# Gated linear attention: q and k computed with tokens on the partitions, then transposed to head-major tiles

## The chip, the cores and the metric

The program runs on all 8 cores of one Trainium2 chip. Each core takes one element of the batch, with all weights, and the cores don't talk to each other. The metric is device time in microseconds, of the slowest core. A core has TensorE (PE, matmuls, results in 8 PSUM banks), VectorE (DVE), ScalarE (ACT), GpSimd (POOL) and SyncE (SP); each runs its own instructions in order and waits for others on semaphores. Here POOL and SP mostly issue transfers.

## The reference

A two-layer encoder. Each layer normalises its input to h, projects it (`z = h @ w_in`), runs three branches (pooling, spatial gating, gated linear attention), and joins them through gates and an output projection. On a core there are 2048 prompt tokens and 64 sample tokens. The change is inside the third branch:

```python
log_a = jax.nn.log_sigmoid((z_lr @ wa2 + ba).astype(jnp.float32)) / GLA_NORMALIZER
# per token and head (4 heads, 128 key and 256 value columns each):
#   S_t = diag(a_t) S_{t-1} + k_t^T v_t ;  o_t = q_t S_t
# in blocks: bc = cumsum(log_a); scores = (q e^bc)(k e^-bc)^T below the diagonal
#   o = scores @ v + (q e^bc) @ S ;  S = e^bc[last] * (S + (k e^-bc)^T v)
y_c = rmsnorm(o, gla_g).reshape(B, T, D_CV) * jax.nn.silu(g_c)
```

The kernel uses blocks of 128 tokens.

## The kernel before

h lies in SBUF transposed (`hT`, 8 chunks of 128 channels by 2112 tokens, bf16). A layer runs branch A, branch B, the attention phase, its gate, the joining matmuls and the output. The attention phase goes over 17 tiles: 16 of 128 prompt tokens and one of 64 sample tokens. Its weights for z_lr, q, k and v are loaded ahead by POOL into a weight arena and released when the phase ends.

The phase is a software pipeline, written by `pipeline(stages, n)`: in step s, stage i works on tile s - i, and within a step the stages are emitted from the last to the first. Each engine executes what it gets in exactly this order. A small scheduler (`Sched`) adds the semaphore waits from readers and writers of each buffer. The stages of a tile are:

- s0: the rank-16 projection of z_lr (eight matmuls of 128 columns), copied out by ScalarE.
- s1: the decay matmul (`wa2`, fp32, 17 rows, 512 columns), and Exp and Ln on ScalarE, giving `lsb`, token-major, one column for each key channel.
- s2: the cumulative sum over tokens as four fp32 matmuls, one per head, which give channels on the partitions; two Exps (`eq`, `ek`).
- s3: q and k, head-major: 32 matmuls of 128 columns each, weights stationary, tokens moving. VectorE multiplies by `eq` and `ek` (`qtl`, `ktl`).
- s4: four transposes of `ktl` to token-major (`ktok`, copied by ScalarE); the scores, four matmuls; VectorE's multiply by the mask (`attm`); v, sixteen matmuls of 512 columns, copied out by ScalarE.
- s5: the outputs (eight matmuls into the banks 6 and 7), the state products (four matmuls into two banks); VectorE updates the state `Sf` head by head (scale, then add, eight instructions); ScalarE copies the state to bf16 and takes squares of the outputs; then a scale, Ln and Exp, and VectorE writes four normalised heads.
- s6: eight transposes of the normalised rows, copied by ScalarE into `ycat`.

PSUM banks come from `psum()`, which hands them out in turn, in program order. During this phase the rotation has six banks (`nrot[0] = 6`); 6 and 7 are kept for the outputs. A bank is written again only when all readers of its last content are done, so each taking of a bank waits for the readers of what was taken six before.

The profile gives helpers' lines: L430 is `mm` (one group of matmuls: q, k, v in wide form, decay, rank 16), L439 `mm_groups` (several groups in one bank), L446 `transposes`, L451 any ScalarE activation, L455 `dve_tt` (the mask and k's multiply among them), L459 `dve_ts`, L463 `dve_stt`, L466 `dve_copy`.

Of the kernel before, what the change touches and what calls it, by code (L numbers as in the profile page):

```python
# [197 lines left out]
def build_program():  # L198
# [49 lines left out]
    with ExitStack() as es:  # L248
# [353 lines left out]
        for l in range(DEPTH):  # L602
# [233 lines left out]
            def pC_s3(t):  # L836
                c0, R = TILES[t]
                eq_, eqr = eq[t % 4]
                ek_, ekr = ek[t % 2]
                pq, pqr = psum()  # L840
                pq3 = pq[:, :].rearrange("p (h i) -> p h i", i=128)
# [8 lines left out]
                dve_stt(q_[:, :, 0:R], pq3[:, :, 0:R], QS, eq_[:, :, 0:R], ALU.mult, ALU.mult, [pqr, eqr], [qr_])  # L850
                dve_tt(k_[:, :, 0:R], pk3[:, :, 0:R], ek_[:, :, 0:R], ALU.mult, [pkr, ekr], [kr_])

            def pC_s4(t):
# [3 lines left out]
                pkt, pktr = psum()
                pkt3 = pbf(pkt)[:, 0:512].rearrange("p (h d) -> p h d", d=128)
                transposes([(pkt3[0:R, h, :], k_[:, h, 0:R], ident_b) for h in range(4)], None, [kr_, r_identb], [pktr])
                kt_, ktr_ = ktok[t % 2]  # L860
                act(kt_[0:R, :], pbf(pkt)[0:R, 0:512], AF.Copy, [pktr], [ktr_])
# [12 lines left out]

            def pC_s5(t):
                c0, R = TILES[t]
                sq = 0 if t < 16 else 1
                eq_, eqr = eq[t % 4]
                q_, qr_ = qtl[t % 3]
                kt_, ktr_ = ktok[t % 2]  # L880
# [41 lines left out]
            def pC_s6(t):  # L922
# [247 lines left out]
```

How the kernel before makes its waits and increments, by code:

```python
    def emit(self, eng, engine, sems):  # L132
        for (waits, fn, tok, inc) in self.ops[eng]:
            for (sem, val) in waits:
                engine.wait_ge(sems[sem], val)
            if fn is not None:
                ins = fn(engine)
                ins.then_inc(sems[tok[0]], inc)
```

## Time and profile before

| | |
|---|---|
| runs | 2116.31 and 2134.0 us, median 2125.16 |
| profiled execution | 2122.73 us; span of its slowest core 2121.2 us |
| spans of the cores | 2093.4 to 2121.2 us |
| busy, share of the span | PE 83%, PE weight loads 44%, DVE 45%, ACT 34%, POOL 7% |
| the chain that ended last | PE 59%, DVE 18%, issue 9%, ACT 7%, DMA 5% |
| attention phase, layer 0 | about 370 to 673 us |
| attention phase, layer 1 | about 1400 to 1695 us |

The profile is of one execution on the slowest core. Busy PE counts matmuls at whatever clock was granted; the granted clock is a share of 2.4 GHz, so 0.50 is 1.2 GHz. The chain that ended last is followed back from the last instruction, at each step to what released it. In a timeline, equal instructions in a row are merged into one line with a count; the time in brackets is how long the engine idled before, and after the arrow is what released it. fp32 matmuls show as two instructions each.

### The profile page before, as it was taken

What the parts mean: (1) busy time and instruction counts of PE and PEld (TensorE: products, weight loads), DVE (VectorE), ACT (ScalarE), POOL (GpSimd) and SP (SyncE); (2) the same over time, 40 slices, a digit from 0 to 9 for tenths busy, and PEclk for the clock granted to TensorE, in tenths of its full rate; (3) what the DMA queues carried; (4) which work ended last, traced back from release to release, by engine and by line L of the source; (5) the groups of instructions that cost most, each with busy time, mean ns of one, the idle gap of its engine ahead of it and who ended that gap; (6) DMA issues with size and microseconds to landing.
All of it is one profiled execution on the core that took longest, in us unless ns stands there. A gap on an engine that the chain in (4) does not pass through costs nothing.

```text
span 2121.2 us, 32418 instructions; the slowest of 8 cores (2093.4 to 2121.2 us)
## 1 busy us (share of the span) xinstructions
PE 1757.7 (83%) x11052; PEld 940.4 (44%) x11052; DVE 961.7 (45%) x1781; ACT 727.3 (34%) x1631; POOL 158.6 (7%) x131
## 2 busy tenths in 40 slices
PE   1466779989985999999984667988888499999997
PEld 0222334666662444444442233456666344444443
DVE  0565563244443344444487546324444434444445
ACT  0541122455453222222384121335555332222233
POOL 1000000000000110000142000000000100000025
PEclk9579899887786999999997989989889699999998
DMA  9920120200006562123392011050000514310235
GB/s 191 199 34 1 22 43 1 41 2 1 1 2 123 76 86 36 18 29 61 71 282 56 0 25 18 3 80 2 1 1 1 85 16 51 50 20 12 41 120 209
DMA packets 103541, 111.82 MB, mean 53 GB/s; under 512 B 7690, under 2 KB 92298, under 8 KB 103376
## 3 DMA queue, kind: packets, MB, share of 16 engines
q0 software_dynamic: 84592, 61.19, 21.6%
q1 hardware_dynamic: 18788, 48.56, 6.8%
q8 instruction: 92, 1.51, 0.3%
q14 instruction: 69, 0.57, 0.1%
HBM read 151.13 MB, written 19.78 MB: 81 GB/s over the span
## 4 chain that ended last, share of the span: by engine, by line
PE 59%; DVE 18%; issue 9%; ACT 7%; DMA 5%; DVEq 1%; ACTq 0%; POOL 0%; POOLq 0%; another core or an unknown queue 0%; SPq 0%
PE bank L430 51%; DVE arena L463 7%; ACT arena L451 7%; PE bank L439 6%; DVE arena L455 6%; DVE arena L459 4%; DMA arena<-ada_w 2%; PE bank L446 2%; DVE arena L726 1%; DMA arena<-w_in 1%; DVEq L135 1%; DMA arena<-sgla 1%; DMA o_gla<-arena 1%; ACTq L135 0%; DVE arena L727 0%
## 5 line engine op out<-in xcount | busy, mean ns | idle before, releaser
L430 PE MATMUL bank<-arena 128*128 128x512 bf16 (+4 forms) x6956 | 1386.1, 360 | 158.1 <-DVE arena L455 56.2
L430 PEld LDWEIGHTS bank<-arena 128*128 128x128 bf16 (+3 forms) x6956 | 616.0, 101 | 887.1 <-issue 283.8
L451 ACT ACTIVATE arena<-bank 128x512 f32<-128x512 f32 (+9 forms) x968 | 501.4, 528 | 975.1 <-PE bank L430 613.4
L455 DVE TENSOR_TENSOR arena<-bank,arena 128x512 f32<-128x512 f32 (+5 forms) x396 | 262.1, 664 | 429.6 <-PE bank L430 378.1
L455 DVE TENSOR_TENSOR arena<-arena 128x512 bf16<-128x512 f32 (+14 forms) x500 | 321.2, 643 | 229.6 <-ACT arena L451 196.2
L439 PE MATMUL bank<-arena 128*128 128x128 bf16 (+6 forms) x3328 | 325.3, 251 | 67.0 <-ACT arena L451 44.6
L463 DVE SCALAR_TENSOR_TENSOR arena<-bank,arena 128x256 bf16<-128x256 f32 (+6 forms) x414 | 231.4, 559 | 270.1 <-PE bank L439 156.2
L439 PEld LDWEIGHTS bank<-arena 128*128 128x128 bf16 (+4 forms) x3328 | 262.1, 116 | 128.7 <-issue 87.7
L451 ACT ACTIVATE arena<-arena 128x1 f32<-128x1 f32 (+5 forms) x409 | 199.4, 495 | 347.9 <-DVE arena L463 135.8
L446 PE MATMUL bank<-arena 128*128 128x128 bf16 (+5 forms) x768 | 88.2, 273 | 129.1 <-ACT arena L451 53.6
L459 DVE TENSOR_SCALAR arena<-arena 128x256 f32<-128x256 f32 (+2 forms) x270 | 72.7, 271 | 150.3 <-ACT arena L451 131.4
L446 PEld LDWEIGHTS bank<-arena 128*128 128x128 bf16 (+5 forms) x768 | 67.2, 130 | 155.4 <-issue 151.1
L93 POOL DMA_DIRECT2D arena<-w_in x48 | 42.2, 881 | 1006.4 <-PE bank L430 875.2
L1074 POOL TENSOR_TENSOR arena<-arena 128x1024 f32<-128x1024 f32 (+1 forms) x34 | 79.9, 2350 | 152.7 <-DVE arena L455 125.2
L451 ACT ACT_TABLE_LOAD x16 | 20.5, 1283 | 62.3 <-DVE arena L459 35.3
L459 DVE TENSOR_SCALAR arena<-bank,arena 128x512 f32<-128x512 f32 (+1 forms) x34 | 27.5, 810 | 30.4 <-ACT arena L451 30.4
L451 ACT ACTIVATION_READ_ACCUMULATOR arena<-bank 128x1 f32 (+1 forms) x204 | 39.5, 194 | 0.0
L93 POOL DMA_DIRECT2D arena<-ada_w x12 | 10.5, 889 | 329.9 <-PE bank L439 261.7
L463 DVE SCALAR_TENSOR_TENSOR arena<-arena 128x512 bf16<-128x512 f32 (+2 forms) x42 | 26.4, 629 | 4.7 <-DVE arena L455 0.4
L726 DVE BATCH_NORM_STATS2 arena<-bank 128x6 f32<-128x512 f32 (+1 forms) x34 | 23.5, 692 | 7.5 <-PE bank L430 7.5
L93 POOL DMA_DIRECT2D arena<-w_oa x8 | 6.1, 758 | 244.4 <-PE bank L439 243.9
L93 POOL DMA_DIRECT2D arena<-w_out x4 | 3.5, 877 | 133.6 <-PE bank L430 114.7
(22 smaller groups left out, 40.3 us busy)
## 6 DMA issues: line engine op xcount, KB each, us to landing
arena<-w_in POOLq DMA_DIRECT2D x22, 1024.0 KB, 14.9
arena<-xin SPq DMA_DIRECT2D x32, 512.0 KB, 12.5
arena<-ada_w POOLq DMA_DIRECT2D x12, 1024.0 KB, 17.4
arena<-w_in POOLq DMA_DIRECT2D x24, 512.0 KB, 6.3
x1s<-arena SPq DMA_DIRECT2D x16, 512.0 KB, 11.4
arena<-x1s SPq DMA_DIRECT2D x16, 512.0 KB, 5.1
y<-arena SPq DMA_DIRECT2D x16, 512.0 KB, 3.6
arena<-w_oc POOLq DMA_DIRECT2D x8, 512.0 KB, 6.2
```

What stands on the lines that cost most here:

```text
L93: return e.dma_start(out=out, in_=in_, **kw)
L135: engine.wait_ge(sems[sem], val)
L430: ins = pe.matmul(out, lhsT=l, rhs=r, start=(i == 0), stop=(i == n - 1))
L439: ins = pe.matmul(out, lhsT=l, rhs=r, start=(i == 0), stop=(i == n - 1))
L446: ins = pe.transpose(out=out, in_=in_, identity=idn)
L451: S.op("act", lambda a, out=out, in_=in_, func=func, kw=kw: a.activation(out=out, in_=in_, func=func, **kw), reads, writes)
L455: S.op("dve", lambda v, o=out, a=in0, b=in1, op=op: v.tensor_tensor(out=o, in0=a, in1=b, op=op), reads, writes)
L459: v.tensor_scalar(out=o, in0=a, scalar1=s1, scalar2=s2, op0=op0, op1=op1), reads, writes)
L463: v.scalar_tensor_tensor(out=o, in0=a, scalar=s, in1=b, op0=op0, op1=op1), reads, writes)
L726: S.op("dve", lambda v, o=st_[0:R, 0:6], i=pvb[0:R, :]: v.bn_stats(out=o, in_=i), [pvr], [str_])
L1074: g.tensor_tensor(out=o, in0=a, in1=b, op=ALU.add), [xr, tr], [xr])
```

## The change

q and k are computed token-major: eight matmuls of 512 columns each, with the tokens as the stationary operand and the weights moving. The cumulative sum is also token-major now, one fp32 matmul of 512 columns instead of four of 128. Because the state update needs the decay at the block's end with channels on the partitions, four fp32 matmuls of one column compute it by themselves (`pbl`), and a small Exp puts it into `ebt`. VectorE's multiplies write `qtok` and `ktok`; a new stage s4 transposes both into head-major tiles, q's copied by ScalarE and k's by VectorE. The transposes of the old s4 are gone, since `ktok` exists. The old stages s4 to s6 become s5 to s7, so the pipeline has eight stages, and a step takes 14 banks from the rotation instead of 12.

```diff
             def pC_s2(t):
...
-                pbc3 = pbc[:, :].rearrange("p (h i) -> p h i", i=128)
-                mm_groups([(pbc3[:, h, 0:R], [(l_[0:R, h * 128:(h + 1) * 128], ucum[0:R, 0:R])]) for h in range(4)],
-                          [lr_, r_ucum], [pbcr])
-                eq_, eqr = eq[t % 4]
-                ek_, ekr = ek[t % 2]
-                act(eq_[:, :, 0:R], pbc3[:, :, 0:R], AF.Exp, [pbcr], [eqr])
-                act(ek_[:, :, 0:R], pbc3[:, :, 0:R], AF.Exp, [pbcr], [ekr], scale=-1.0)
+                mm(pbc[0:R, :], [(ucum[0:R, 0:R], l_[0:R, :])], [lr_, r_ucum], [pbcr])
+                pbl, pblr = psum()
+                mm_groups([(pbl[:, h:h + 1], [(l_[0:R, h * 128:(h + 1) * 128], ucum[0:R, R - 1:R])]) for h in range(4)],
+                          [lr_, r_ucum], [pblr])
...
+                act(eq_[0:R, :], pbc[0:R, :], AF.Exp, [pbcr], [eqr])
+                act(ek_[0:R, :], pbc[0:R, :], AF.Exp, [pbcr], [ekr], scale=-1.0)
+                act(eb_[:, :], pbl[:, 0:4], AF.Exp, [pblr], [ebr])
 
             def pC_s3(t):
...
-                mm_groups([(pq3[:, h, 0:R], [(wq_v[:, k, h * 128:(h + 1) * 128], hT[:, k, c0:c0 + R]) for k in range(8)])
-                           for h in range(4)], [wq_r] + rhC(t), [pqr])
+                mm(pq[0:R, :], [(hT[:, k, c0:c0 + R], wq_v[:, k, :]) for k in range(8)], [wq_r] + rhC(t), [pqr])
                 pk, pkr = psum()
-                pk3 = pk[:, :].rearrange("p (h i) -> p h i", i=128)
-                mm_groups([(pk3[:, h, 0:R], [(wk_v[:, k, h * 128:(h + 1) * 128], hT[:, k, c0:c0 + R]) for k in range(8)])
-                           for h in range(4)], [wk_r] + rhC(t), [pkr])
+                mm(pk[0:R, :], [(hT[:, k, c0:c0 + R], wk_v[:, k, :]) for k in range(8)], [wk_r] + rhC(t), [pkr])
+                qk_, qkr_ = qtok[t % 2]
+                kt_, ktr_ = ktok[t % 4]
+                dve_stt(qk_[0:R, :], pq[0:R, :], QS, eq_[0:R, :], ALU.mult, ALU.mult, [pqr, eqr], [qkr_])
+                dve_tt(kt_[0:R, :], pk[0:R, :], ek_[0:R, :], ALU.mult, [pkr, ekr], [ktr_])
+
+            def pC_s4(t):
...
+                pqT, pqTr = psum()
+                pqT3 = pbf(pqT)[:, 0:512].rearrange("p (h i) -> p h i", i=128)
+                transposes([(pqT3[:, h, 0:R], qk_[0:R, h * 128:(h + 1) * 128], ident_b[0:R, 0:R]) for h in range(4)],
+                           None, [qkr_, r_identb], [pqTr])
+                act(q_[:, :, 0:R], pqT3[:, :, 0:R], AF.Copy, [pqTr], [qr_])
+                pkT, pkTr = psum()
+                pkT3 = pbf(pkT)[:, 0:512].rearrange("p (h i) -> p h i", i=128)
+                transposes([(pkT3[:, h, 0:R], kt_[0:R, h * 128:(h + 1) * 128], ident_b[0:R, 0:R]) for h in range(4)],
+                           None, [ktr_, r_identb], [pkTr])
+                dve_copy(k_[:, :, 0:R], pkT3[:, :, 0:R], [pkTr], [kr_])
...
-            pipeline([pC_s0, pC_s1, pC_s2, pC_s3, pC_s4, pC_s5, pC_s6], NTILE)
+            pipeline([pC_s0, pC_s1, pC_s2, pC_s3, pC_s4, pC_s5, pC_s6, pC_s7], NTILE)
```

How this moves the instructions is seen in one step of layer 0. First PE, from the scores to the matmul that waits for the bank of the scores. Before (the scores stand in bank 4; then v in 5 and 0, q in 1, k in 2, the cumulative sum in 3, and the decay matmul in 4 again):

```order
L439 MATMUL bank4<-arena 128x128 x3
L430 MATMUL bank5<-arena 128x512 [waits s_e_act]
L430 MATMUL bank5<-arena 128x512 x7
L430 MATMUL bank0<-arena 128x512 [waits s_e_act]
L430 MATMUL bank0<-arena 128x512 x7
L439 MATMUL bank1<-arena 128x128 [waits s_e_dve]
L439 MATMUL bank1<-arena 128x128 x31
L439 MATMUL bank2<-arena 128x128 [waits s_e_dve]
L439 MATMUL bank2<-arena 128x128 x31
L439 MATMUL bank3<-arena 128x128 [waits s_e_act]
L439 MATMUL bank3<-arena 128x128 x3
L430 MATMUL bank4<-arena 128x512 [waits s_e_dve]
```

The last row is the decay matmul; everything of this step's q, k and cumulative sum stands ahead of it.

PE in the same place now (scores in bank 1; v in 2 and 3, the transposes of q and k in 4 and 5, q in 0, k in 1):

```order
L439 MATMUL bank1<-arena 128x128 x3
L430 MATMUL bank2<-arena 128x512 [waits s_e_act]
L430 MATMUL bank2<-arena 128x512 x7
L430 MATMUL bank3<-arena 128x512 [waits s_e_act]
L430 MATMUL bank3<-arena 128x512 x7
L446 MATMUL bank4<-arena 128x128 [waits s_e_act]
L446 MATMUL bank4<-arena 128x128 x3
L446 MATMUL bank5<-arena 128x128 [waits s_e_dve]
L446 MATMUL bank5<-arena 128x128 x3
L430 MATMUL bank0<-arena 128x512 [waits s_e_dve]
L430 MATMUL bank0<-arena 128x512 x7
L430 MATMUL bank1<-arena 128x512 [waits s_e_dve]
```

The last row is k's first matmul: it now takes the bank of the scores.

Second, PE from there to the first state product. Before, behind the decay matmul (rank 16, transposes of y, outputs, state product):

```order
L430 MATMUL bank5<-arena 16x128 [waits s_e_act]
L430 MATMUL bank5<-arena 16x128 x7
L446 MATMUL bank0<-arena 128x128 [waits s_e_act]
L446 MATMUL bank0<-arena 128x128 x7
L439 MATMUL bank6<-arena 128x256 x4
L439 MATMUL bank7<-arena 128x256 x4
L439 MATMUL bank1<-arena 128x256 [waits s_e_dve]
```

Seven rows lie between the wait and the first state product.

Now, behind k's first matmul:

```order
L430 MATMUL bank1<-arena 128x512 x7
L430 MATMUL bank2<-arena 128x512 [waits s_e_act]
L439 MATMUL bank3<-arena 128x1 [waits s_e_act]
L439 MATMUL bank3<-arena 128x1 x3
L430 MATMUL bank4<-arena 128x512 [waits s_e_act]
L430 MATMUL bank5<-arena 16x128 [waits s_e_dve]
L430 MATMUL bank5<-arena 16x128 x7
L446 MATMUL bank0<-arena 128x128 [waits s_e_dve]
L446 MATMUL bank0<-arena 128x128 x7
L439 MATMUL bank6<-arena 128x256 x4
L439 MATMUL bank7<-arena 128x256 x4
L439 MATMUL bank1<-arena 128x256 [waits s_e_dve]
```

The rest of k, the cumulative sum, the end decay and the decay matmul have come between the wait and the state product.

Third, VectorE in the same step, from the scale of the squares to k's multiply. Before (normalisations from banks 6 and 7, the mask from bank 4, the multiplies of q and k from 1 and 2):

```order
L459 TENSOR_SCALAR arena<-arena 128x4 [waits s_e_act]
L463 SCALAR_TENSOR_TENSOR arena<-bank6,arena 128x256 [waits s_e_act]
L463 SCALAR_TENSOR_TENSOR arena<-bank6,arena 128x256 [waits s_e_dve]
L463 SCALAR_TENSOR_TENSOR arena<-bank7,arena 128x256 [waits s_e_dve] x2
L455 TENSOR_TENSOR arena<-bank4,arena 128x512 [waits s_e_pe]
L463 SCALAR_TENSOR_TENSOR arena<-bank1,arena 128x512 [waits s_e_pe]
L455 TENSOR_TENSOR arena<-bank2,arena 128x512 [waits s_e_pe]
```

The mask stands behind the four normalisations.

Now:

```order
L459 TENSOR_SCALAR arena<-arena 128x4 [waits s_e_act]
L463 SCALAR_TENSOR_TENSOR arena<-bank6,arena 128x256 [waits s_e_act]
L463 SCALAR_TENSOR_TENSOR arena<-bank6,arena 128x256 [waits s_e_dve]
L463 SCALAR_TENSOR_TENSOR arena<-bank7,arena 128x256 [waits s_e_dve] x2
L455 TENSOR_TENSOR arena<-bank1,arena 128x512 [waits s_e_pe]
L466 COPY arena<-bank5 128x512 [waits s_e_pe]
L463 SCALAR_TENSOR_TENSOR arena<-bank0,arena 128x512 [waits s_e_pe]
L455 TENSOR_TENSOR arena<-bank1,arena 128x512 [waits s_e_pe]
```

The order is the same, with the new copy of k behind the mask; the mask and k's multiply read the same bank.

## Rows read from the trace of the kernel before

**Rows 1.** The page, part 1: engine, busy us, share of the span, instructions.

```profile
PE 1757.7 (83%) x11052; PEld 940.4 (44%) x11052; DVE 961.7 (45%) x1781; ACT 727.3 (34%) x1631; POOL 158.6 (7%) x131
```

**Rows 2.** Timeline, PE, one step of layer 1: start us, busy us, instructions, idle before.

```profile
1556.35 1.63 PE L430 MATMUL bank<-arena 17*128 17x512 f32 x10 [1.34 <-DVE arena L455]
1557.92 0.62 PE L446 MATMUL bank<-arena 128*128 128x128 bf16 x8
1558.37 1.47 PE L439 MATMUL bank<-arena 128*128 128x256 bf16 x12
...
1560.13 3.62 PE L430 MATMUL bank<-arena 128*128 128x512 bf16 x16
1563.58 3.74 PE L439 MATMUL bank<-arena 128*128 128x128 bf16 x64
1568.24 1.13 PE L439 MATMUL bank<-arena 128*128 128x128 f32 x8 [0.92 <-ACT arena L451]
1570.71 1.64 PE L430 MATMUL bank<-arena 17*128 17x512 f32 x10 [1.34 <-DVE arena L455]
```

**Rows 3.** Timeline, DVE, the same step.

```profile
1559.80 0.48 DVE L463 SCALAR_TENSOR_TENSOR arena<-bank,arena 128x256 f32<-128x256 f32 x1 [2.14 <-PE bank L439]
...
1566.75 0.17 DVE L459 TENSOR_SCALAR arena<-arena 128x4 f32<-128x4 f32 x1 [3.32 <-ACT arena L451]
1567.71 2.25 DVE L463 SCALAR_TENSOR_TENSOR arena<-bank,arena 128x256 bf16<-128x256 f32 x4 [0.79 <-ACT arena L451]
1569.88 0.68 DVE L455 TENSOR_TENSOR arena<-bank,arena 128x512 bf16<-128x512 f32 x1
```

**Rows 4.** Timeline, PE and DVE, one step of layer 0.

```profile
490.47 2.80 PE L430 MATMUL bank<-arena 17*128 17x512 f32 x10 [1.34 <-DVE arena L455]
...
496.55 0.48 DVE L463 SCALAR_TENSOR_TENSOR arena<-bank,arena 128x256 f32<-128x256 f32 x1 [4.76 <-PE bank L439]
...
507.45 2.71 PE L430 MATMUL bank<-arena 17*128 17x512 f32 x10 [1.34 <-DVE arena L455]
```

**Rows 5.** Stretch: length, busy PE, PEld, DVE, ACT, POOL, granted clock, DMA share, GB/s.

```profile
491.00:497.00 6.00, 6.00 (x34) 3.79 (x33) 1.24 (x3) 2.50 (x4) 0.00 (x0) 0.50 0.01 3
```

**Rows 6.** Timeline, PE, first and last turns of both layers, and a wait for weights.

```profile
411.11 2.04 PE L430 MATMUL bank<-arena 17*128 17x512 f32 x10 [1.33 <-DVE arena L455]
...
626.00 0.61 PE L446 MATMUL bank<-arena 128*128 128x128 bf16 x8 [1.29 <-DVE arena L455]
...
638.29 1.01 PE L446 MATMUL bank<-arena 128*128 128x128 bf16 x8 [4.61 <-DVE arena L463]
...
1420.38 6.34 PE L430 MATMUL bank<-arena 128*128 128x512 bf16 x16 [3.93 <-DMA arena<-w_in]
...
1445.13 1.84 PE L430 MATMUL bank<-arena 17*128 17x512 f32 x10 [1.34 <-DVE arena L455]
...
1648.58 1.01 PE L446 MATMUL bank<-arena 128*128 128x128 bf16 x8 [1.39 <-DVE arena L455]
...
1662.12 1.01 PE L446 MATMUL bank<-arena 128*128 128x128 bf16 x8 [4.60 <-DVE arena L463]
```

**Rows 7.** Stretches behind three long idle times of PE, columns as in rows 5.

```profile
638.30:643.80 5.50, 5.50 (x32) 3.68 (x33) 3.02 (x9) 2.81 (x9) 0.00 (x0) 0.50 1.23 201
...
1420.40:1425.40 5.00, 5.00 (x12) 1.76 (x13) 0.00 (x0) 0.60 (x1) 0.00 (x0) 0.50 1.23 206
...
1662.10:1664.90 2.80, 2.78 (x18) 2.24 (x19) 1.29 (x4) 1.58 (x4) 0.49 (x1) 0.51 0.68 73
```

**Rows 8.** Groups, PE, 1556.3 to 1570.7: form and count, busy us, mean ns, idle before.

```profile
L430 PE MATMUL bank<-arena 17*128 17x512 f32 x2 | 1.1, 624 | 1.3 <-DVE arena L455 1.3
```

**Rows 9.** Timeline, PE: fp32 transposes of two rows; decay matmuls of two early steps.

```profile
58.90 1.12 PE L446 MATMUL bank<-arena 2*128 2x2 f32 x16 [2.39 <-DVE arena L463]
...
387.03 1.67 PE L430 MATMUL bank<-arena 17*128 17x512 f32 x10
...
397.15 1.66 PE L430 MATMUL bank<-arena 17*128 17x512 f32 x10
```

More of the change, by code:

```diff
@@ L783, in build_program @@
             lsb = [bCs.alloc([128, 512], F32, f"lsb{i}") for i in range(2)]
-            eq = [bCs.alloc([128, 4, 128], F32, f"eq{i}") for i in range(4)]
-            ek = [bCs.alloc([128, 4, 128], F32, f"ek{i}") for i in range(2)]
+            eqt = [bCs.alloc([128, 512], F32, f"eqt{i}") for i in range(2)]
+            ekt = [bCs.alloc([128, 512], F32, f"ekt{i}") for i in range(2)]
+            qtok = [bCs.alloc([128, 512], BF16, f"qtok{i}") for i in range(2)]
+            ktok = [bCs.alloc([128, 512], BF16, f"ktok{i}") for i in range(4)]
             qtl = [bCs.alloc([128, 4, 128], BF16, f"qtl{i}") for i in range(3)]
             ktl = [bCs.alloc([128, 4, 128], BF16, f"ktl{i}") for i in range(2)]
-            ktok = [bCs.alloc([128, 512], BF16, f"ktok{i}") for i in range(2)]
             attm = [bCs.alloc([128, 4, 128], BF16, f"attm{i}") for i in range(2)]
@@ L794, in build_program @@
             stC = [bCt.alloc([128, 16], F32, f"stC{i}") for i in range(2)]
+            ebt = [bCt.alloc([128, 4], F32, f"ebt{i}") for i in range(5)]
             junkc, r_junkc = bCt.alloc([128, 256], BF16, "junkc")
@@ L802, in build_program @@
             S.op("dve", lambda v, o=Sbb[1][0]: v.memset(o, 0.0), [], [Sbb[1][1]])
-            cC = {}
             def rhC(t):
@@ new lines, in pC_s2 @@
+                pbl, pblr = psum()
+                mm_groups([(pbl[:, h:h + 1], [(l_[0:R, h * 128:(h + 1) * 128], ucum[0:R, R - 1:R])]) for h in range(4)],
+                          [lr_, r_ucum], [pblr])
+                eq_, eqr = eqt[t % 2]
+                ek_, ekr = ekt[t % 2]
+                eb_, ebr = ebt[t % 5]
+                act(eq_[0:R, :], pbc[0:R, :], AF.Exp, [pbcr], [eqr])
+                act(ek_[0:R, :], pbc[0:R, :], AF.Exp, [pbcr], [ekr], scale=-1.0)
+                act(eb_[:, :], pbl[:, 0:4], AF.Exp, [pblr], [ebr])
@@ L836, in pC_s3 @@
             def pC_s3(t):
                 c0, R = TILES[t]
-                eq_, eqr = eq[t % 4]
-                ek_, ekr = ek[t % 2]
+                eq_, eqr = eqt[t % 2]
+                ek_, ekr = ekt[t % 2]
                 pq, pqr = psum()
-                pq3 = pq[:, :].rearrange("p (h i) -> p h i", i=128)
-                mm_groups([(pq3[:, h, 0:R], [(wq_v[:, k, h * 128:(h + 1) * 128], hT[:, k, c0:c0 + R]) for k in range(8)])
-                           for h in range(4)], [wq_r] + rhC(t), [pqr])
+                mm(pq[0:R, :], [(hT[:, k, c0:c0 + R], wq_v[:, k, :]) for k in range(8)], [wq_r] + rhC(t), [pqr])
@@ L848, in pC_s3 @@
+                dve_tt(kt_[0:R, :], pk[0:R, :], ek_[0:R, :], ALU.mult, [pkr, ekr], [ktr_])
+            def pC_s4(t):
+                c0, R = TILES[t]
+                qk_, qkr_ = qtok[t % 2]
+                kt_, ktr_ = ktok[t % 4]
                 q_, qr_ = qtl[t % 3]
                 k_, kr_ = ktl[t % 2]
-                dve_stt(q_[:, :, 0:R], pq3[:, :, 0:R], QS, eq_[:, :, 0:R], ALU.mult, ALU.mult, [pqr, eqr], [qr_])
-                dve_tt(k_[:, :, 0:R], pk3[:, :, 0:R], ek_[:, :, 0:R], ALU.mult, [pkr, ekr], [kr_])
@@ L853, in pC_s4 @@
-            def pC_s4(t):
+                pqT, pqTr = psum()
[5 more added lines that the diff above has]
+                pkT3 = pbf(pkT)[:, 0:512].rearrange("p (h i) -> p h i", i=128)
@@ L854, in pC_s4, with pC_s5 @@
+                transposes([(pkT3[:, h, 0:R], kt_[0:R, h * 128:(h + 1) * 128], ident_b[0:R, 0:R]) for h in range(4)],
+                           None, [ktr_, r_identb], [pkTr])
+                dve_copy(k_[:, :, 0:R], pkT3[:, :, 0:R], [pkTr], [kr_])
+            def pC_s5(t):
                 c0, R = TILES[t]
@@ L856, in pC_s4 @@
                 k_, kr_ = ktl[t % 2]
[L857 to L861, printed above, removed]
                 pat, patr = psum()
@@ L873, in pC_s4, with pC_s6 @@
                     act(v_[0:R, hf * 512:(hf + 1) * 512], pv_[0:R, :], AF.Copy, [pvr_], [vr_])
-            def pC_s5(t):
+            def pC_s6(t):
                 c0, R = TILES[t]
                 sq = 0 if t < 16 else 1
-                eq_, eqr = eq[t % 4]
+                eb_, ebr = ebt[t % 5]
                 q_, qr_ = qtl[t % 3]
-                kt_, ktr_ = ktok[t % 2]
+                kt_, ktr_ = ktok[t % 4]
                 at_, atr_ = attm[t % 2]
@@ L903, in pC_s5 @@
                     for h in (2 * hf, 2 * hf + 1):
-                        dve_ts(Sf[:, h, :], Sf[:, h, :], eq_[:, h, R - 1:R], None, ALU.mult, ALU.bypass, [r_Sf, eqr], [r_Sf])
-                        dve_stt(Sf[:, h, :], pkv[:, (h % 2) * 256:(h % 2 + 1) * 256], eq_[:, h, R - 1:R], Sf[:, h, :],
-                                ALU.mult, ALU.add, [pkvr, eqr, r_Sf], [r_Sf])
+                        dve_ts(Sf[:, h, :], Sf[:, h, :], eb_[:, h:h + 1], None, ALU.mult, ALU.bypass, [r_Sf, ebr], [r_Sf])
+                        dve_stt(Sf[:, h, :], pkv[:, (h % 2) * 256:(h % 2 + 1) * 256], eb_[:, h:h + 1], Sf[:, h, :],
+                                ALU.mult, ALU.add, [pkvr, ebr, r_Sf], [r_Sf])
                 if t in (15, 16):
@@ L920, in pC_s5, with pC_s7 @@
                             st_[0:R, 8 + h:9 + h], glag_bc[0:R, :], ALU.mult, ALU.mult, [por, str_, r_glag], [ycr_])
-            def pC_s6(t):
+            def pC_s7(t):
                 c0, R = TILES[t]
```

## The prediction

> **What bounds the kernel now.** I read the page first (TensorE is busy most of the span [rows 1]), then the timeline of one step of the attention phase, because the change stands only there. In a step that ran wholly at the full clock the first decay matmul of a tile starts at 1556.35 and its counterpart of the next step at 1570.71: 14.36 us [rows 2]. Before the latter PE sat 1.34 us, released by VectorE line 455 [rows 2], and that is the mask multiply, the only line 455 before it [rows 3]. So the step is a ring. PE runs the decay and rank-16 matmuls, the transposes of y, the outputs and the first state product, 3.45 us until VectorE begins its state update at 1559.80. From there it is VectorE and ScalarE alone: state update, state copy, squares (to 1566.75), Ln and Exp (to 1567.71), four normalisations (to 1569.88), mask, PE again at 1570.71: 10.91 us [rows 3]. In a slower step the same two parts last 6.08 us (490.47 to 496.55) and 10.90 us (to 507.45) [rows 4], with a granted clock of 0.50, the 1.2 GHz level, through the first part [rows 5]. So the second part is fixed, and of PE's work only what lies between the mask and the first state product is on the path. Thirteen such turns took 214.9 us in layer 0 (411.11 to 626.00, 16.53 each) and 203.5 us in layer 1 (1445.13 to 1648.58, 15.65 each) [rows 6].
>
> **Where the mask wait goes.** A step used to take 12 banks from a rotation of six, so the decay matmul (11th) waited for the scores' bank (5th), which the mask reads. Now a step takes 14: pyt, two state products, scores, two v, two transposes, q, k, cumulative decay, end decay, decay input, rank 16. The one that is six behind the scores is k. The order shows it: k writes the bank of the scores, with a wait on VectorE, and the mask still stands behind the four normalisations. So k, both cumulative matmuls and all that followed the old wait now come behind the mask, one after the other.
>
> **Cost of each part, at the full clock.**
> - k: eight 512-column matmuls. The sixteen of v take 3.45 us from start to the next row's start (1560.13 to 1563.58) [rows 2], so 1.73 us, new on the path. q stands ahead of the wait, beside the tail, and costs nothing; without that cover it would be 1.73 more. As work, wide and narrow are alike: sixteen wide are 3.45 us, the 64 narrow ones 3.74 busy, drain included [rows 2]; so at most 0.3 us of PE is saved, where PE waits anyway. The Trainium skill (TensorE: Matmul & The Clock Gate, section Back-to-back issue gap) gives about 131 ns for each 512-column matmul in a sustained stream; by that, an estimate, k is 1.05 us and the whole sum 18 us lower, 2266. The trace disagrees: v runs at 216 ns each.
> - Cumulative decay, now one matmul of 512 fp32 columns; its nearest is the decay matmul, also 512 fp32 columns: 1.1 us for its two instructions [rows 8]. It moves from before the wait to behind it: 1.1.
> - End decay, four matmuls of one column with 128x128 fp32 blocks as weights. No row has it. Below: sixteen with two rows as weights took 1.12 us [rows 9], so eight 0.56. Above: the old cumulative group, eight instructions with the same blocks as weights, 1.13 [rows 2]. I take 1.0, near the latter, since the weights are the same.
> - The second set of four transposes (0.23 us by the eight in 0.45, 1557.92 to 1558.37 [rows 2]) and the copy on VectorE cost nothing. The transposes lie beside the tail. The copy (nearest: VectorE's 128x512 multiply with a bank, 0.68 [rows 3]) and q's multiply run beside k, and k's multiply has 5.5 us of PE work (1.1 + 1.0 + 3.45) until the next state product needs VectorE. ScalarE's third Exp covers four columns and is wanted four steps later. Without these covers: 0.23 and 0.68 per turn.
> - Buffers: each new tile is overwritten at least a step after its last reader, so none adds a wait.
>
> Full-clock ring: 14.36 + 1.73 + 1.1 + 1.0 = 18.2 us.
>
> **The clock.** From 1559.80 to k PE has 3.78 us (state product, scores, transposes, v), 0.23 and q's 1.73: 5.8 us of the 10.9. It then idles about 5 us in one stretch. Where it did that (3.93, 4.61 and 4.60 us), it came back at 0.50 and stayed there for at least 5.0, 5.5 and 2.8 us [rows 6, 7]. A mean of 4.4 us at half the rate costs 2.2 us. The ends: nothing (a full-clock step exists [rows 2], though after shorter gaps) and the whole serial section at half, 7.25 us. I take 2.2, as these rows are the nearest: 20.4 us per turn. The Trainium skill (same page, section A second HAM failure mode: psum-queue depth-cycling) says that cycling through PSUM banks with pauses between groups makes the clock swing between its two levels. The trace agrees (0.50 in [rows 5]); by that rule the sum keeps its 2.2 us per turn (2284), without it the sum is 2222.
>
> **The sum.**
> - Thirteen turns of 20.4 are 265.2 us: +50.3 in layer 0, +61.8 in layer 1.
> - The pipeline is one step deeper. At its start that adds a step without the ring: 10.1 us (387.03 to 397.15 [rows 9]) less v and scores (3.7), plus end decay in four steps (4.0): 10 us. At its end there is a 14th turn with k but without the cumulative, decay and rank-16 matmuls: 18.2 - 1.1 - 1.0 - 1.6 + 2.2 = 16.7 us. The old drain (12.29 and 13.54 us to the next transposes [rows 6] and what follows) stays. Together 26.7 per layer, 53.4.
> - In layer 1 v's weights are first used a step later, so the wait of 3.93 us for their transfer [rows 6] goes: -4. The other weights are requested when this phase closes its own, as before, so no stage behind moves against another.
> - 50.3 + 61.8 + 53.4 - 4 = +161.5 us. The profiled execution took 2122.7 us, 2.5 below the median of the runs (2125.2), so the sum stands as well against that: **2284 us**, 7.5% slower.
>
> **Rivals.**
> - *The clock stays full* in most turns. For: all of [rows 2]. Against: the idle is twice what PE had there. 13 turns of 17.75 to 18.2: +43 to +55, depth 2 x 24.5, less 4: 2211 to 2222, up to 2245 with a small toll. Chance 0.12.
> - *The clock stays at half through the serial section.* For: in 490 to 496 it did. Against: the 2.8 us row. 25.45 us per turn: +116 + 127, depth 2 x 30, less 4: about 2422; from a turn of 21.8 on it is this case, 2325 to 2422. Chance 0.10.
> - *The bank wait does not bind*, the other side: PE reaches k after the mask is done, and the step is paced by PE's own work. That is 14.36 less the two waits (0.92 and 1.34 [rows 2]) = 12.1, less 0.3, plus 0.23 and 1.0: 13.0 us. The data chain mask, outputs, state allows it: 10.9 + 1.9 (1557.92 to 1559.80). 26 turns: -80, depth +46, less 4: 2085, not slower; with the toll that the clock takes now (2.2 and 1.3 per turn, 45 us) 2130. It decides where PE's work from the first state product to k exceeds 10.9 us; it is 5.8, and 11.5 only if all of it ran at half. Chance 0.08.
>
> **Chances and range.** The forecast (turns of 19.1 to 21.8 us, 2245 to 2325) gets 0.70. The range of 2215 to 2340 leaves out the third rival (0.08), most of the second (0.08) and the bottom of the first (0.02). About 2% (2083 to 2168) is what a measurement tells from no change. Slower 0.92; same 0.05 and faster 0.03 come from the third rival.
>
> **What would show it.** In the new profile k's first matmul should carry PE's longest wait of a step, about 5 us, released by VectorE line 455; the decay matmul should wait for nothing; steps should last about 20 us, of which some 10.9 lie between the first state product and k; the granted clock should be 0.50 behind the wait. A turn of 18 us says that the clock was wrong, one of 13 to 16 that the wait was. PE's instruction count falls, and its busy time outside this phase stays.

## Result: 6.1% slower, as forecast in kind and a little less in size

| | before | after |
|---|---|---|
| median of the runs | 2122.97 us (10 runs) | 2253.78 us (11 runs) |
| profiled execution | 2122.73 us | 2256.03 us |
| span of the slowest core | 2121.2 us | 2254.5 us |
| ratio after to before, 95% interval | | 1.061 [1.0587, 1.0634] |

The forecast was 2284 us with a range of 2215 to 2340. The ratios and run times from here on leave out executions in which one die ran at a lower clock than the other; without them the medians are 2122.5 and 2252.5 us (8 runs each). By these the change costs 130.0 us, and 133.3 by the profiled executions, where +161.5 was forecast.

The page's part 1, after (columns as in [rows 1]):

```profile
PE 1808.8 (80%) x9624; PEld 882.9 (39%) x9624; DVE 977.2 (43%) x1815; ACT 729.3 (32%) x1665; POOL 158.5 (7%) x131
```

PE has 1428 instructions fewer than in [rows 1] and is busy 51.1 us longer. About 21 us of that are work (0.80 us in each of 26 turns, see the last experiment). Most of the rest is the same matmuls spending more time at a lower clock: it costs 2.6 us in a turn now (shown below), where it cost 2.2 and 1.3 in the two layers (the averages of 16.53 and 15.65 us per turn less the 14.36 of the full clock). PE's share of the span fell from 83% to 80%, since it also waits more. How much, the timeline of PE shows: in layer 0 the first decay matmul, the first turn, two turns in the middle, and the last wait (start, busy, instructions, idle before and its releaser):

```profile
375.52 1.64 PE L430 MATMUL bank<-arena 17*128 17x512 f32 x10 [0.67 <-ACT arena L451]
...
424.88 5.28 PE L430 MATMUL bank<-arena 128*128 128x512 bf16 x10 [5.03 <-DVE arena L455]
...
568.21 5.28 PE L430 MATMUL bank<-arena 128*128 128x512 bf16 x10 [5.01 <-DVE arena L455]
573.28 1.08 PE L439 MATMUL bank<-arena 128*128 128x1 f32 x8
574.28 1.66 PE L430 MATMUL bank<-arena 17*128 17x512 f32 x10
575.88 0.62 PE L446 MATMUL bank<-arena 128*128 128x128 bf16 x8
576.34 1.70 PE L439 MATMUL bank<-arena 128*128 128x256 bf16 x16
577.87 3.62 PE L430 MATMUL bank<-arena 128*128 128x512 bf16 x16
...
588.66 5.28 PE L430 MATMUL bank<-arena 128*128 128x512 bf16 x10 [5.00 <-DVE arena L455]
...
688.09 3.59 PE L430 MATMUL bank<-arena 128*64 128x512 bf16 x8 [5.23 <-DVE arena L455]
691.61 1.03 PE L446 MATMUL bank<-arena 128*128 128x128 bf16 x8
```

Each turn now starts with k: the row "x10" at 568.21 holds k's eight matmuls and the two instructions of the cumulative decay, behind 5.01 us of idle that VectorE line 455 ends. The decay matmul, which carried the wait in [rows 2], starts at 574.28 without any. From 568.21 to 588.66 a turn is 20.45 us; it was 14.36 at the full clock in [rows 2], and 16.53 on average in layer 0 [rows 6].

VectorE in the same turn:

```profile
564.25 0.17 DVE L459 TENSOR_SCALAR arena<-arena 128x4 f32<-128x4 f32 x1 [3.32 <-ACT arena L451]
565.21 2.25 DVE L463 SCALAR_TENSOR_TENSOR arena<-bank,arena 128x256 bf16<-128x256 f32 x4 [0.79 <-ACT arena L451]
567.38 0.68 DVE L455 TENSOR_TENSOR arena<-bank,arena 128x512 bf16<-128x512 f32 x1
567.98 0.41 DVE L466 COPY arena<-bank 128x512 bf16<-128x512 bf16 x1
...
577.77 0.48 DVE L463 SCALAR_TENSOR_TENSOR arena<-bank,arena 128x256 f32<-128x256 f32 x1 [4.94 <-PE bank L439]
```

This is the sequence of [rows 3], nearly to the hundredth: scale, four normalisations in 2.25 us, mask. The mask runs from 567.38, and k starts when it has ended. The state update begins at 577.77, so the turn splits into 9.56 us of PE behind the wait (568.21 to 577.77) and 10.89 us of VectorE and ScalarE (577.77 to 588.66). In [rows 2, 3] the parts were 3.45 and 10.91: the whole loss is in the first one.

The clock in that turn (columns as in [rows 5]; the last three of each row are granted clock, DMA share, GB/s):

```profile
563.20:566.00 2.80, 0.00 (x0) 0.00 (x0) 0.85 (x3) 2.15 (x8) 0.00 (x0) 1.00 0.00 0
566.00:568.20 2.20, 0.00 (x0) 0.03 (x1) 1.99 (x5) 0.77 (x2) 0.00 (x0) 0.66 0.00 0
568.20:573.20 5.00, 5.00 (x10) 1.99 (x11) 1.74 (x4) 0.00 (x0) 0.00 (x0) 0.50 0.00 0
573.20:577.70 4.50, 4.50 (x40) 3.40 (x39) 0.00 (x0) 3.26 (x7) 0.00 (x0) 0.96 0.00 0
```

PE does nothing in the first two stretches; the clock falls towards their end, and k and the cumulative decay run at 0.50, the 1.2 GHz level. The row "x10" takes 5.28 us here and 2.75 at the full clock (q four times, below); so k, 1.73 us at 2.4 GHz, takes about twice that, on the critical path.

Layer 1 shows the same, and the ends of both phases (five rows of after, then the four of before that [rows 6] does not have):

```profile
737.88 22.31 PE L430 MATMUL bank<-arena 128*128 128x512 bf16 x96
...
1466.77 2.04 PE L430 MATMUL bank<-arena 17*128 17x512 f32 x10 [0.85 <-ACT arena L451]
...
1516.96 5.28 PE L430 MATMUL bank<-arena 128*128 128x512 bf16 x10 [5.31 <-DVE arena L455]
...
1783.65 1.89 PE L430 MATMUL bank<-arena 128*64 128x512 bf16 x8 [3.63 <-DVE arena L455]
...
1827.33 22.84 PE L430 MATMUL bank<-arena 128*128 128x512 bf16 x92
```

```profile
371.26 1.64 PE L430 MATMUL bank<-arena 17*128 17x512 f32 x10 [0.82 <-ACT arena L451]
...
673.07 31.36 PE L430 MATMUL bank<-arena 128*128 128x512 bf16 x160
...
1397.96 2.35 PE L430 MATMUL bank<-arena 17*128 17x512 f32 x10 [0.95 <-ACT arena L451]
...
1695.24 25.10 PE L430 MATMUL bank<-arena 128*128 128x512 bf16 x107
```

The wide matmuls at 737.88 and 1827.33 (before: 673.07 and 1695.24) are the first work behind the phase. These rows cut each phase into three parts:

| part of the phase | layer 0: before, after, difference | layer 1: before, after, difference | forecast (layers 0, 1) |
|---|---|---|---|
| first decay matmul to the first turn | 39.85, 49.36, +9.5 | 47.17, 50.19, +3.0 | +10, +6 |
| thirteen turns | 214.89, 263.21, +48.3 | 203.45, 266.69, +63.2 | +50.3, +61.8 |
| last turn to the work behind the phase | 47.07, 49.79, +2.7 | 46.66, 43.68, -3.0 | +16.7, +16.7 |
| sum | +60.5 | +63.3 | +77.0, +84.5 |

The phases cost 123.8 us. The other 9.5 us of the 133.3 between the two spans lie outside: the first decay matmul comes 4.3 us later, the stretch between the phases is 728.89 instead of 724.89 us, and what follows is 427.17 instead of 425.96. The two profiles are of different cores (7 after, 3 before), and that is where the 9.5 us come from. Read on all eight cores of the same two executions, the two phases together take 589.0 us before and 723.1 after on average, +134.1, and everything outside them 1521.9 and 1522.1. By parts, the averages (layers 0, 1) are +9.6 and +5.7 for the starts, +57.2 and +62.0 for the turns, +0.8 and -1.3 for the ends.

### The profile page after: what moved, and what is told of

The parts are those of the page before. It is cut to its first block, busy times and chain, and to the rows that moved or that the text cites. A ratio compares the mean times of both kernels' runs of the same rounds, so it can differ in the third digit from the quotient of the medians.

```text
span 2254.5 us, 29784 instructions; the slowest of 8 cores (2232.2 to 2254.5 us)
## 1 busy us (share of the span) xinstructions
PE 1808.8 (80%) x9624; PEld 882.9 (39%) x9624; DVE 977.2 (43%) x1815; ACT 729.3 (32%) x1665; POOL 158.5 (7%) x131
## 4 chain that ended last, share of the span: by engine, by line
PE 62%; DVE 18%; issue 9%; ACT 7%; DMA 3%; DVEq 1%; another core or an unknown queue 1%; ACTq 0%; SPq 0%; POOLq 0%
PE bank L430 55%; DVE arena L463 7%; ACT arena L451 6%; DVE arena L455 6%; PE bank L439 5%; DVE arena L459 4%; PE bank L446 2%; DVE arena L726 1%; DVEq L135 1%; DMA arena<-sgla 1%; DMA arena<-gla_wa 1%; DMA arena<-sgu_w 1%; ACTq L135 0%; DVE arena L727 0%
## 5 line engine op out<-in xcount | busy, mean ns | idle before, releaser
L430 PE MATMUL bank<-arena 128*128 128x512 bf16 (+6 forms) x7568 | 1604.6, 373 | 258.7 <-DVE arena L455 160.7
L430 PEld LDWEIGHTS bank<-arena 128*128 128x128 bf16 (+4 forms) x7568 | 689.9, 104 | 1082.0 <-issue 449.6
L451 ACT ACTIVATE arena<-bank 128x512 f32<-128x512 f32 (+10 forms) x1002 | 503.3, 517 | 1137.8 <-PE bank L430 771.8
L455 DVE TENSOR_TENSOR arena<-bank,arena 128x512 f32<-128x512 f32 (+6 forms) x396 | 262.3, 666 | 514.2 <-PE bank L430 460.2
L439 PE MATMUL bank<-arena 128*128 128x256 bf16 (+6 forms) x1152 | 162.0, 265 | 41.8 <-DVE arena L459 23.2
L446 PE MATMUL bank<-arena 128*128 128x128 bf16 (+3 forms) x904 | 83.9, 242 | 135.9 <-ACT arena L451 55.2
L439 PEld LDWEIGHTS bank<-arena 128*128 128x128 bf16 (+3 forms) x1152 | 132.1, 140 | 114.6 <-issue 90.8
L446 PEld LDWEIGHTS bank<-arena 128*128 128x128 bf16 (+3 forms) x904 | 65.4, 115 | 165.3 <-issue 155.0
L466 DVE COPY arena<-bank 128x512 bf16<-128x512 bf16 (+4 forms) x46 | 15.4, 345 | 27.2 <-PE bank L446 27.2
```

The costliest lines, as they stand in the source:

```text
L430: ins = pe.matmul(out, lhsT=l, rhs=r, start=(i == 0), stop=(i == n - 1))
L439: ins = pe.matmul(out, lhsT=l, rhs=r, start=(i == 0), stop=(i == n - 1))
L446: ins = pe.transpose(out=out, in_=in_, identity=idn)
L451: S.op("act", lambda a, out=out, in_=in_, func=func, kw=kw: a.activation(out=out, in_=in_, func=func, **kw), reads, writes)
L455: S.op("dve", lambda v, o=out, a=in0, b=in1, op=op: v.tensor_tensor(out=o, in0=a, in1=b, op=op), reads, writes)
L466: S.op("dve", lambda v, o=out, i=in_: v.tensor_copy(out=o, in_=i), reads, writes)
```

## Experiments

The theory was the forecast's: k inherits the bank of the scores, so it waits for the mask, which stands behind the normalisations on VectorE, and the idle lowers the clock. The rival was that the change's added work on PE costs the time by itself, with or without a wait. A second question was what each half, order and clock, is worth.

### The mask ahead of the normalisations

The scores and mask of a tile, and the state update of the tile before, are emitted first; the squares and normalisations come behind the mask. Nothing is left out, and bank order is as in the changed kernel.

```diff
             def pC_s5(t):
...
                        ALU.mult, [patr, r_masku], [atr_])
+
+            def pC_s5b(t):
+                c0, R = TILES[t]
                 v_, vr_ = vb[t % 2]
...
                                 ALU.mult, ALU.add, [pkvr, ebr, r_Sf], [r_Sf])
+                cP[t] = pos
+
+            def pC_s6b(t):
...
+                pos = cP.pop(t)
                 if t in (15, 16):
...
-            pipeline([pC_s0, pC_s1, pC_s2, pC_s3, pC_s4, pC_s5, pC_s6, pC_s7], NTILE)
+            pipeline_lag([(pC_s7, 7), (pC_s6, 6), (pC_s5, 5), (pC_s6b, 6), (pC_s5b, 5), (pC_s4, 4), (pC_s3, 3), (pC_s2, 2),
+                          (pC_s1, 1), (pC_s0, 0)], NTILE)
```

> The changed kernel with one thing moved: on VectorE the mask multiply stands right behind the state update, ahead of the scale and the four normalisations; PE and ScalarE keep their order. Theory (k waits for the bank of the scores, and the mask is late because it stands behind the normalisations): k's wait ends about 6 us earlier, the ring is then paced by PE's own 13.0 us or by normalisations, transposes of y, outputs, state update (12 to 13 us); turns of 13 to 14.5 us instead of 20.4, 26 turns, so 2254 - 26 x 6.5 = about 2085 us. Rival (the added work, the deeper pipeline and the token-major form cost the time): nothing of that is touched, so 2254.

Measured: 2077.25 us, ratio 0.9785 [0.9754, 0.9815] to the kernel before. Two turns of PE, and VectorE inside the second:

```profile
502.71 1.10 PE L430 MATMUL bank<-arena 128*128 128x512 f32 x2 [0.82 <-ACT arena L451]
...
516.45 1.10 PE L430 MATMUL bank<-arena 128*128 128x512 f32 x2 [0.82 <-ACT arena L451]
```

```profile
525.30 0.68 DVE L455 TENSOR_TENSOR arena<-bank,arena 128x512 bf16<-128x512 f32 x1
...
528.70 0.17 DVE L459 TENSOR_SCALAR arena<-arena 128x4 f32<-128x4 f32 x1 [2.72 <-ACT arena L451]
```

The mask now runs 3.4 us before the scale that it used to follow. A turn is 13.74 us, and the only idle left is 0.82 us in front of the cumulative decay, which waits for ScalarE. One place in VectorE's order is thus worth 175.2 us of the changed kernel (2252.5 to 2077.25), more than the change cost. With the same matmuls the kernel is faster than before, which the rival of PE's own work can't give.

### The scores behind v

v is issued ahead of the scores. So the scores take a later bank, and k no longer stands six behind them.

```diff
                 k_, kr_ = ktl[t % 2]
+                v_, vr_ = vb[t % 2]
+                for hf in range(2):
+                    pv_, pvr_ = psum()
...
                 pat, patr = psum()
                 pat3 = pat[:, :].rearrange("p (h i) -> p h i", i=128)
...
-                v_, vr_ = vb[t % 2]
-                for hf in range(2):
-                    pv_, pvr_ = psum()
...
```

> The changed kernel with the scores issued behind v instead of ahead of it, the mask still behind the normalisations. The bank that is taken six after the scores is then that of the end decay, so k and the cumulative matmul come ahead of the mask wait (k then waits for ScalarE's first copy of v, some 8.5 us behind the state product). Theory: ring 8.5 + 1.7 + 1.1 + 1.0 + 3.45 = 15.8 us at the full clock, with 1 to 2 us of toll 16.8 to 17.8; about 2254 - 26 x 3 = 2175 us (2160 to 2190). Rival (work and depth): the same work, so 2254.

Measured: 2162.28 us, ratio 1.018 [1.0147, 1.0212].

```profile
521.04 4.43 PE L430 MATMUL bank<-arena 128*128 128x512 bf16 x10 [2.56 <-ACT arena L451]
...
538.13 4.43 PE L430 MATMUL bank<-arena 128*128 128x512 bf16 x10 [2.56 <-ACT arena L451]
```

Only the place of the scores has changed, behind v in PE's order and so in the order of the banks; the mask still stands behind the normalisations. The wait of k has another releaser: ScalarE, which copies v out of the bank that k takes now. It ends sooner (2.56 us of idle instead of 5.01) and the turn is 17.09 us instead of 20.45. So which operation waits here, and for whom, is set by what lies six takings back.

### One more bank per step

A bank is taken and not used ahead of q, so that q, not k, gets the bank of the scores.

```diff
             def pC_s3(t):
...
+                psum()
                 pq, pqr = psum()
```

> The changed kernel with one bank of the rotation passed over ahead of q, and nothing else: the bank of the scores then falls to q, so q too comes behind the mask wait. Theory: 1.73 us more in the serial section at the full clock and a little more toll: turns of 22.3 instead of 20.4, about 2254 + 26 x 1.9 = 2303 us (2295 to 2320). Rival (it is not this bank's wait that sets the turn): no change, 2254.

Measured: 2284.55 us in a single execution, so there is no ratio; 2295 to 2320 was expected. The profile is of another execution, and the turns are from its core 1, whose span was 2285.8 us (columns as above):

```profile
515.20 6.24 PE L430 MATMUL bank<-arena 128*128 128x512 bf16 x18 [6.75 <-DVE arena L455]
...
536.56 5.80 PE L430 MATMUL bank<-arena 128*128 128x512 bf16 x18 [6.76 <-DVE arena L455]
...
557.48 7.28 PE L430 MATMUL bank<-arena 128*128 128x512 bf16 x18 [6.75 <-DVE arena L455]
...
579.87 6.33 PE L430 MATMUL bank<-arena 128*128 128x512 bf16 x18 [6.75 <-DVE arena L455]
```

The wait moves to q: "x18" is q, k and the cumulative decay, and the idle before it is longer by about q's 1.73 us (6.75 instead of 5.01). That q's place beside the tail costs nothing, and that it is 1.73 us without that cover, was a step of the forecast. Yet the turns shown are 21.36, 20.92 and 22.39 us, and the eleven between the rows "x18" of layer 0 21.6 on average, less than the 22.3 expected. The clock of the first says why:

```profile
508.50:512.00 3.50, 0.00 (x0) 0.00 (x0) 0.17 (x1) 2.76 (x11) 0.00 (x0) 1.00 0.00 0
512.00:515.20 3.20, 0.01 (x1) 0.04 (x2) 2.69 (x6) 1.67 (x4) 0.00 (x0) 0.50 0.00 0
515.20:518.00 2.80, 2.80 (x7) 1.01 (x8) 0.18 (x1) 0.00 (x0) 0.00 (x0) 0.50 0.00 0
```

It falls to 0.50 at about 512, where PE idles anyway, and some 3.2 us of the low clock pass with nothing to slow. Against a full-clock ring of 17.86 (next experiment) plus 1.73, the toll (what the low clock adds to a turn) is 1.3 to 2.8 us in the eleven turns, 2.0 on average, and 2.6 in the changed kernel: the longer idle costs more idle, but on average not more toll. The toll differs from turn to turn with the time at which the clock comes back (the row "x18" takes 5.80 to 7.29 us). One execution is thin evidence for the total; the wait is the same in every turn.

### q computed four times

PE's idle is filled with work that changes nothing: q's eight matmuls run four times over, ahead of the wait.

```diff
             def pC_s3(t):
...
-                mm(pq[0:R, :], [(hT[:, k, c0:c0 + R], wq_v[:, k, :]) for k in range(8)], [wq_r] + rhC(t), [pqr])
+                mm_groups([(pq[0:R, :], [(hT[:, k, c0:c0 + R], wq_v[:, k, :]) for k in range(8)]) for _ in range(4)],
+                          [wq_r] + rhC(t), [pqr])
```

> The changed kernel in which q's eight matmuls are done four times over into the same bank (each pass starts anew, so q is the same): 5.2 us more PE work per step in the 5.0 us in which PE idles ahead of k. Theory (a turn pays 2.2 us because PE comes back from its idle time at half clock): with the idle time filled the clock stays full, turns of 18.3 instead of 20.4, so about 2200 us, faster although PE does 24 matmuls more per tile; 2235 if half of the toll stays. Rival (the clock level has nothing to do with the idle time, or the 20.4 us are PE's work): not faster, 2254 to 2290.

Measured: 2215.21 us, ratio 1.0426 [1.0393, 1.046].

```profile
511.04 2.75 PE L430 MATMUL bank<-arena 128*128 128x512 bf16 x10
...
521.99 7.07 PE L439 MATMUL bank<-arena 128*128 128x512 bf16 x32
528.90 2.75 PE L430 MATMUL bank<-arena 128*128 128x512 bf16 x10
```

```profile
517.99 0.48 DVE L463 SCALAR_TENSOR_TENSOR arena<-bank,arena 128x256 f32<-128x256 f32 x1 [4.00 <-PE bank L439]
...
528.07 0.68 DVE L455 TENSOR_TENSOR arena<-bank,arena 128x512 bf16<-128x512 f32 x1
```

```profile
505.00:557.00 52.00, 52.00 (x312) 28.34 (x311) 22.68 (x51) 24.25 (x62) 0.00 (x0) 1.00 0.00 1
```

The first fence is PE, the second VectorE, the third a stretch of nearly three turns: PE is busy for all 52 us and the clock is 1.00. A turn is 17.86 us. The mask still ends the ring: the state update begins at 517.99, the next k 10.91 us later, 0.15 us after the mask has ended, as in the changed kernel. But k, the cumulative decay and all that follows run at full speed: from k to the state update it is 6.95 us (511.04 to 517.99) instead of 9.56. So the toll of the clock is 20.45 - 17.86 = 2.6 us per turn. PE's own work is just as long by now (12.68 us in the last version below, and 5.2 for the three extra sets of eight), so more filling would cost time. Twenty-four more matmuls per tile made the kernel 37 us faster than the changed one, about half of 26 x 2.6 = 68 us. The early steps of the pipeline have no idle to hide them: from the first decay matmul to the first turn, layer 0 takes 65.4 us instead of 49.3 on the same core. That is where the expectation of a larger gain failed.

### The squares ahead of the state copy

On ScalarE, the squares, which the tail waits for, go ahead of the copy of the state.

```diff
-                if t < 15:
-                    act(Snew, Sf, AF.Copy, [r_Sf], [r_Snew])
                 for h in range(4):
                     po, por = pos[h // 2]
                     act(junkc[0:R, :], po[0:R, (h % 2) * 256:(h % 2 + 1) * 256], AF.Square, [por], [r_junkc, str_],
                         accum_out=st_[0:R, h:h + 1])
+                if t < 15:
+                    act(Snew, Sf, AF.Copy, [r_Sf], [r_Snew])
```

> The changed kernel with ScalarE's squares ahead of the state copy and the mask left where it is, behind the normalisations. Theory: the tail between the first state product and the mask loses 2.4 us (10.9 to 8.5), k's wait shrinks by as much, and the toll of the clock a little: turns of 17 to 18 instead of 20.4, about 2254 - 26 x 2.9 = 2178 us (2165 to 2200). Rival (work and depth): 2254.

Measured: 2151.39 and 2153.6 us, two executions, too few for a ratio.

```profile
506.95 4.15 PE L430 MATMUL bank<-arena 128*128 128x512 bf16 x10 [2.47 <-DVE arena L455]
...
523.94 4.07 PE L430 MATMUL bank<-arena 128*128 128x512 bf16 x10 [2.47 <-DVE arena L455]
...
540.92 2.74 PE L430 MATMUL bank<-arena 128*128 128x512 bf16 x10 [2.47 <-DVE arena L455]
...
556.22 4.27 PE L430 MATMUL bank<-arena 128*128 128x512 bf16 x10 [2.47 <-DVE arena L455]
```

The wait is the same one, halved, and the first turn is 16.99 us, 3.46 less, though the wait is only 2.54 shorter: the rest is toll, since behind the shorter idle the row "x10" takes 4.15 us instead of 5.28. In the turn from 540.92 the row takes 2.74 us, as at the full clock, and the turn is 15.30 us: the 17.86 of the ring less 2.54, so this is a second measure of the full-clock ring. Why the clock did not fall in that turn is open. The tail is thus a sum of what ScalarE and VectorE do ahead of the mask, and shortening it by another way than moving the mask works too.

### The same two moves in the kernel before

The mask ahead of the normalisations, alone (k's copy out of its bank is split off and stays behind, as it was), and then with the squares first:

```diff
             def pC_s4(t):
...
-                kt_, ktr_ = ktok[t % 2]
-                act(kt_[0:R, :], pbf(pkt)[0:R, 0:512], AF.Copy, [pktr], [ktr_])
+                cK[t] = (pkt, pktr)
...
-            pipeline([pC_s0, pC_s1, pC_s2, pC_s3, pC_s4, pC_s5, pC_s6], NTILE)
+            pipeline_lag([(pC_s6, 6), (pC_s5, 5), (pC_s4, 4), (pC_s5b, 5), (pC_s4b, 4), (pC_s3, 3), (pC_s2, 2),
+                          (pC_s1, 1), (pC_s0, 0)], NTILE)
```

> The kernel before the change, with its mask multiply moved on VectorE to right behind the state update, as in e1_mask_first. Theory: the wait that the change moved was already the kernel's limit; PE's own work is 12.1 us and the next wait (cumulative matmul for ScalarE's copy of the transposed k) gives 13.2: turns of 13.2 instead of 16.1 (mean), 26 turns, about 2123 - 26 x 2.9 = 2048 us (2035 to 2065), and below the changed kernel with the same move (2079) by the 0.6 us per turn that the change adds to PE. Rival (head-major matmuls of 128 columns hold the old kernel, and the change pays once the wait is gone): above 2079.

> e5_before_mask_first with ScalarE's squares issued ahead of the state copy, so that they run beside the state update. Theory: nothing waits on the path but PE, turns of 12.1 to 12.6 us, about 2123 - 26 x 3.8 = 2024 us (2010 to 2040). Rival (the tail of VectorE and ScalarE is not on the path any more): as e5.

Measured: 0.9689 [0.9664, 0.9714] for the mask alone (2055.67 to 2059.6 us), and 2008.67 us, ratio **0.9456 [0.9423, 0.9489]**, with the squares first as well. The latter is the fastest version of this study and beats both kernels. Its turns, and a stretch of 40 us:

```profile
507.85 1.66 PE L430 MATMUL bank<-arena 17*128 17x512 f32 x10
...
519.73 1.66 PE L430 MATMUL bank<-arena 17*128 17x512 f32 x10
```

```profile
505.00:545.00 40.00, 40.00 (x435) 30.01 (x433) 24.40 (x55) 27.34 (x66) 0.00 (x0) 1.00 0.01 2
```

PE never waits, and the step is its own work, 11.88 us at the full clock. With these matmuls that is the bound of a step, and the kernel before was 2.5 to 4.7 us per step above it.

### Both moves in the changed kernel

The two edits shown above, together, in the changed kernel.

> e1_mask_first (the changed kernel, mask ahead of the normalisations) with ScalarE's squares ahead of the state copy. Theory: the 0.82 us in which PE waits for ScalarE goes, turns of 13.0 us, PE's own work; 2079 - 26 x 0.75 = about 2060 us. It stays some 26 x 0.9 = 23 us plus one deeper step (about 20 us in both layers) above e6: what the change costs when no wait stands in its way. Rival (wide matmuls save PE time): at or below e6.

Measured: 2033.77 us, ratio 0.9574 [0.9545, 0.9602].

```profile
509.53 1.66 PE L430 MATMUL bank<-arena 17*128 17x512 f32 x10
...
522.21 1.66 PE L430 MATMUL bank<-arena 17*128 17x512 f32 x10
```

Without the wait a turn is 12.68 us, 0.80 more than the same moves give in the kernel before. This is the price of the change itself, as work: from start to start in the two timelines, end decay 0.88 us (521.33 to 522.21), four more transposes 0.23, less 0.30 for wide q and k with the cumulative decay (4.31 instead of 4.61): 0.81. Over 26 turns it is 21 of the 25 us between the two versions; the rest may be the deeper pipeline, which no run separates. With VectorE's and ScalarE's order left as it was, these 25 us became 130.

## Why the prediction was right, and which term was not

- **The wait** was named rightly: k's first matmul, 5.01 us, VectorE line 455, in each turn, and none at the decay matmul. Undoing it at VectorE (the mask first) or in the banks (the scores behind v) removes it or gives it another releaser. The rival that the bank wait doesn't bind is refuted by the 5 us.
- **The ring at full clock** was put at 18.2 us and measured 17.86. The terms for the cumulative decay (1.1) and the end decay (1.0) were busy times, which overlap their successor; from start to start, with the mask first, they take 0.94 (502.71 to 503.65) and 0.88 (503.65 to 504.53). That is 0.28 of the 0.34. For the operation that no row had, 0.56 and 1.13 were the bounds and the latter was the near one.
- **The toll of the clock** was 2.2 us, measured 2.6. It is luck that the two errors cancel: 20.4 was forecast per turn, 20.45 came. The rival of a full clock (17.75 to 18.2) describes the kernel with q four times, where PE has no idle; the rival of half speed through the whole section fails by the last stretch of the turn, 0.96.
- **Eight wide matmuls at 131 ns each**, as the Trainium skill (TensorE: Matmul & The Clock Gate, section Back-to-back issue gap) would have it, are not seen: with q four times, 32 of them take 6.91 us from row to row (521.99 to 528.90) at the full clock, 216 ns each.
- **The mis-sized term** is the depth of the pipeline at its end: "At its end there is a 14th turn with k but without the cumulative, decay and rank-16 matmuls: ... 16.7 us". No such turn exists. Both kernels have thirteen turns from the first wait to the last; the deeper pipeline shifts them all by a step, and its longer start counts that already. Behind the last wait, k of the last tile stands alone ahead of the old drain: 3.5 us (688.09 to 691.61) in layer 0, 1.82 (1783.65 to 1785.47) in layer 1. The ends differ by +2.7 and -3.0 us instead of +16.7 each, so 33.7 us of the forecast are not there; the starts are 3.5 us under theirs and the turns 0.5, and 9.5 us lie outside the phases, the difference of the two cores: -33.7 - 3.5 - 0.5 + 9.5 = -28.2, the distance from +161.5 to +133.3. By the averages of the eight cores the ends are 33.9 us under, the starts 0.7 under and the turns 7.1 over, so the term is the same. The negative sign of these two cores in layer 1 belongs to a transfer: near its end ScalarE waits for the sample tile's starting state, and that idle happened to be 8.49 us before and 4.80 after in layer 1.

ScalarE in layer 1, the row that waits for this transfer, after and then before:

```profile
1814.87 1.06 ACT L451 ACTIVATE arena<-arena 128x1024 bf16<-128x1024 f32 x1 [4.80 <-DMA arena<-sgla]
```

```profile
1682.83 1.06 ACT L451 ACTIVATE arena<-arena 128x1024 bf16<-128x1024 f32 x1 [8.49 <-DMA arena<-sgla]
```

- **Costs put at nothing** stayed hidden: VectorE's new copy took 0.41 us (bound: 0.68) beside k, and VectorE was free 4.94 us before the state update.
- **The start** was right in layer 0 (+9.5 for +10). In layer 1 it cost +3.0 for +6 between these two cores, and +5.7 by the averages; the 3.93 us wait for v's weights [rows 6] is gone as forecast, and so is the slow stretch behind it [rows 7], which the forecast had not credited.

## What to carry over

When banks are handed out in rotation, count the takings of a step after every edit: the operation that now lies one rotation behind a late reader inherits its wait, and all that the queue holds behind it moves onto the path. Then ask why the reader is late: here the mask had its input long before and stood behind others in an in-order queue, and moving it gained more than the change had cost. Of a pipeline made deeper by a stage, count the longer start once, and an extra steady turn only if the order shows one more wait at its end.

## What the runs showed of the hardware

- Work without use can pay: with the idle filled by 24 more matmuls a tile, the granted clock stayed at 1.00 for 52 us and the kernel was 37 us faster than the changed one. With 5 us of idle in a turn the next 5 us ran at 0.50.
- The toll does not simply grow with the idle. Behind 2.5 us of idle it was 1.7 us in the first turn shown and nothing in the one of 15.30; behind 5.0 us 2.6; behind 6.75 us, where the clock fell inside the idle, 1.3 to 2.8, 2.0 on average.
- Wide and narrow matmuls cost nearly the same for the same columns: for q, k and the cumulative sum together 4.31 us wide and 4.61 narrow per step, where PE never waits and the clock is 1.00.
